# GpSimd in place of VectorE for the low parts of the last four items of w_in

**Trace summary.** One profiled execution on the slowest core, in us unless ns is written; L12 is line 12 of the kernel. 1 busy time (PEld: TensorE's weight loads), 2 busy tenths in 40 slices (PEclk: granted clock), 3 DMA queues, 4 the chain that ended last, 5 costly groups with the idle time before them and its releaser, 6 DMA issues. The chain is left out here.

```text
span 2293.5 us, 45770 instructions
## 1 busy us (share of the span) xinstructions
PE 2232.6 (97%) x18056; PEld 2099.5 (92%) x18056; DVE 1628.1 (71%) x3097; ACT 1040.6 (45%) x1694; POOL 107.8 (5%) x46
## 2 busy tenths in 40 slices
PE   7999999999999998999899999999999999999998
PEld 7999789999999887999889988999999999888887
DVE  5665768765865575876586667689789975777776
ACT  5443455443544455544363334444444444333333
POOL 0000000000000000000000000078200000000000
PEclk9999999999999998999999998999999999999999
DMA  5564534564556442556332215445444445555554
GB/s 189 175 200 132 173 120 157 175 200 141 168 175 201 136 149 72 182 186 211 119 129 66 90 61 193 157 148 183 147 139 139 142 154 178 191 192 190 192 191 155
DMA packets 99627, 361.08 MB, mean 157 GB/s; under 512 B 11496, under 2 KB 15736, under 8 KB 99328
## 3 DMA queue, kind: packets, MB, share of 16 engines
q1 hardware_dynamic: 99456, 358.65, 47.7%
HBM read 357.55 MB, written 1.05 MB: 156 GB/s over the span
## 5 line engine op out<-in xcount | busy, mean ns | idle before, releaser
L985 DVE TENSOR_TENSOR w_lo<-ring,w_hi 128x1024 fp32r<-128x1024 f32 (+1 forms) x304 | 396.8, 1307 | 216.0 <-ACT w_hi L781 215.3
L781 ACT ACTIVATE w_hi<-ring 128x1024 fp32r<-128x1024 f32 (+1 forms) x304 | 340.7, 1125 | 365.9 <-PE ps L468 333.2
L468 PE MATMUL ps<-x_hi,w_hi 128*128 128x272 f32 (+1 forms) x1568 | 453.1, 289 | 0.9 <-issue 0.3
L468 PE MATMUL ps<-x_hi,w_lo 128*128 128x272 f32 (+1 forms) x1568 | 449.5, 287 | 0.0
L468 PE MATMUL ps<-x_lo,w_hi 128*128 128x272 f32 (+1 forms) x1568 | 447.7, 286 | 0.0
L468 PEld LDWEIGHTS ps<-x_hi,w_hi 128*128 128x128 f32 x1568 | 295.1, 188 | 3.3 <-issue 1.3
L468 PEld LDWEIGHTS ps<-x_lo,w_hi 128*128 128x128 f32 x1568 | 295.3, 188 | 0.1
L468 PEld LDWEIGHTS ps<-x_hi,w_lo 128*128 128x128 f32 x1568 | 294.7, 188 | 0.0
L243 ACT ACTIVATE v_gated_hi<-ring 128x1024 fp32r<-128x1024 f32 x128 | 135.8, 1061 | 213.1 <-PE ps L3104 213.1
L2845 PE MATMUL ps<-tok_hi,u_mid_hi 128*128 128x256 f32 x704 | 204.5, 290 | 0.0
L468 PE MATMUL ps<-hidden_hi,w_hi 128*128 128x272 f32 (+1 forms) x704 | 201.3, 286 | 0.0
(11 more groups left out here) (499 smaller groups left out, 5140.9 us busy)
## 6 DMA issues: line engine op xcount, KB each, us to landing
ring<-in_gate_up SPq DMA_DIRECT2D x176, 512.0 KB, 3.3
ring<-in_peer_v SPq DMA_DIRECT2D x128, 512.0 KB, 3.3
ring<-in_down SPq DMA_DIRECT2D x64, 704.0 KB, 4.1
ring<-in_peer_u_mid SPq DMA_DIRECT2D x88, 512.0 KB, 3.3
ring<-in_w_in SPq DMA_DIRECT2D x46, 512.0 KB, 3.3
ring<-in_peer_u_early SPq DMA_DIRECT2D x40, 512.0 KB, 3.3
ring<-in_project SPq DMA_DIRECT2D x32, 512.0 KB, 3.6
ring<-in_na_qk SPq DMA_DIRECT2D x16, 512.0 KB, 4.1
```

The costliest lines, as they stand in the source:

```text
L468: mm = nc.tensor.matmul(ps[:, bank, 0:ntok], parts[left][:, slot, t * P:(t + 1) * P], rhs[right][:, k, 0:ntok], start=start and n == 0, st ...
L781: A.activation(parts[0][:, n % SLOTS, 0:width[n]], ring[:, n % SLOTS, 0:width[n]], ACT.Copy).then_inc(hi_done.sem, 1)
L985: V.tensor_tensor(parts[1][:, n % SLOTS, 0:width[n]], ring[:, n % SLOTS, 0:width[n]], parts[0][:, n % SLOTS, 0:width[n]].bitcast(F32), ALU ...
```

**Old kernel.**

- median of 3 runs: 2290.24 us
- profiled execution: 2295.25 us, its span 2293.5 us
- TensorE busy, share of the span: 97%
- VectorE busy: 71%
- ScalarE busy: 45%
- GpSimd busy: 107.8 us in 46 instructions (5%)
- low parts of w_in on VectorE (line 2100), 43 of them: 1217 ns each (median)
- stretch of the change: about 1348 to 1388 us of the span

**Computes.**

```python
h = _rmsnorm(x, norm1_g[l])
z = h @ w_in[l]                                  # (256 x 1024) @ (1024 x 46 tiles of 128)
y_rw = _rwkv7(z[..., :RW_COLS], ...)             # ends in a norm of each head over its 64 values
y_ml = _mlstm(z_ml, ...)                         # ends in a norm of each head over its 128 values
gate = jax.nn.sigmoid((z_gate + gate_b[l]).astype(F32))
merged = gate[:, :, 0, :] * (y_rw @ p_rw[l]) + gate[:, :, 1, :] * (y_ml @ p_ml[l])
```

**Modification.** VectorE stops making low parts at item 42. GpSimd gets a program in this stage, which waits until VectorE has made all earlier low parts, and then makes those of items 42 to 45 with the same subtraction, each as soon as ScalarE has made the high part.

```diff
+POOL_FROM = 42
...
             def split_lo(n):
-                if n >= w.n:
+                if n >= POOL_FROM:
                     return
                 dve.wait_ge(hi_done.sem, w.first + n + 1)
                 V.tensor_tensor(parts[1][:, n % N_SPLIT, :], ring[:, n % SLOTS, 0:D], parts[0][:, n % N_SPLIT, :].bitcast(F32),
...
+        def pool_program(pool):
+            pool.wait_ge(lo_done.sem, w.first + POOL_FROM)
+            for n in range(POOL_FROM, w.n):
+                pool.wait_ge(hi_done.sem, w.first + n + 1)
+                pool.tensor_tensor(parts[1][:, n % N_SPLIT, :], ring[:, n % SLOTS, 0:D], parts[0][:, n % N_SPLIT, :].bitcast(F32),
+                                   ALU.subtract).then_inc(lo_done.sem, 1)
+
...
+            @block.gpsimd
+            def _(pool):
+                pool_program(pool)
```

**After the run.** About level: a run takes 0.18% more time than it did.

The changed kernel takes 2295.17 us (median of 12 runs, 2290.84 to 2297.68) against 2290.73 us of the kernel before beside it (12 runs, 2288.00 to 2292.09). The ratio is 1.0018, 95% interval 1.0011 to 1.0025: slower by 4.1 us, between 2.5 and 5.7.

A forecast was written before the change was run, and what follows sets the result against it. TensorE was taken to bound the kernel, waiting once for VectorE's norm of the first mixer's result. Nothing removed from the path, 2.3 us added by GpSimd's hold: 2290.2 + 2.3 = 2292.5 us, range 2289.9 to 2295.3.

The forecast's parts named there:

- one hold: Ahead of the turns, GpSimd's subtraction for item 44 holds VectorE's L2355 about 2.3 us, passed through the chain to TensorE.
- The relief: Four VectorE subtractions of some 1.2 us, items 42 to 45, lie off the path to L2262: nothing removed.
- The rival of operations with an input in PSUM: Item 43's low part holds the last mixing step too, another 2.3 us, 2294.9 us in all; slower by over 0.2%: 0.19.
- The earlier transfers: Transfers released by the third low part start earlier, but the next stage does not wait for them: no gain.
- the pass-on: The hold's 2.3 us go through the serial chain to L2262 and TensorE, adding 2.3 us to the time.

**Why the prediction was right, and which term was too small.**

The forecast was that nothing is gained from VectorE's four subtractions, and that GpSimd's subtraction for item 44 delays the work TensorE waits for by 2.3 us, which pass on to the time in full. The change measured 2295.17 us against 2290.73 beside it.

**The main cause is one hold.** VectorE's operations with two inputs in SBUF wait for a GpSimd subtraction that started just ahead of them. The GpSimd subtraction for item 44 ran from 1362.22 to 1364.61 us, and a 128x8 operation of the second mixer's norm, started at 1362.28, took 2.36 us in place of 0.17. The serial chain behind it passed that on, and TensorE's turn of the normed results started 14.20 us behind VectorE's subtraction of the first mixer's mean in place of 12.01. With only that one subtraction on GpSimd the kernel took 2294.3 us against 2292.1 before; with the other three there it took 2288.8; with all four there, but this one started behind the norms, 2292.4. The forecast named this operation and 2.3 us, and the profile shows 2.2. These are half of the 4.4 us; the other half follows from the delay itself, as told below.

The Trainium skill (SBUF — State Buffer, Who interferes with whom) says that a VectorE instruction with two SBUF inputs contends with a GpSimd instruction that reads SBUF, and that the one issued first keeps the shared ports for its whole length. This trace agrees, with 2.36 us against 0.17.

**The relief was worth nothing there, as forecast.** Four subtractions of 1.2 us went from VectorE. When they were cut to one column and nothing was put in their place, the first turn still started 12.01 us behind that subtraction of the mean, and the kernel took 2291.1 us against 2292.1, with an interval that includes no change (3.2 us faster to 0.9 slower). They had lain where VectorE waited for TensorE or ScalarE, or behind the chain.

**The rival of operations with an input in PSUM did not come.** The forecast put a slower end at 2294.9 us (2292.5 and another 2.3 make 2294.8), for the case that operations with one input in PSUM are held too. The measured time lies near it, but the mechanism is absent. The second GpSimd subtraction ran from 1356.41 to 1358.81 us beside a copy out of PSUM and two products with one input there; they took 0.43 and 0.61 us, as before. The same page and section of the Trainium skill says that a VectorE instruction with at most one SBUF input, outside its two-port modes, does not contend; the trace agrees, with these two times.

**The earlier transfers were worth nothing, as forecast.** The next stage's first item was requested at 1364.6 us in place of 1375.0, but ScalarE began on it only at 1390.7, when TensorE's sequencer left the stage (1388.2 before).

**What was too small is the pass-on.** The forecast took 2.3 us of delay to be 2.3 us of time, with TensorE's work behind the wait of fixed length; from the turn to the next stage it took 17.0 to 20.0 us in the ten profiles. The change measured 4.4 us by the medians (2.5 to 5.7 by the interval of the ratio) and 4.3 us a second time (1.6 to 5.7). A delay of 2.25 us made by VectorE itself at the same place, without GpSimd, measured 4.6 us (2.7 to 7.3). So the same delay costs about 4 us here by the medians, whoever makes it. That the time still lies inside the predicted range, 0.1 us below its upper end, is in part luck, since the second half of the cost was not in the sum.

The likeliest reason for the second half is the clock: TensorE falls to 1.2 GHz in the wait, and the low stretch lasted 6.8, 13.7 or 17.1 us in the profiles with the wait unfilled, up to 12.6 us of it with TensorE at work. In the profiles without GpSimd work there, a stretch of 6.8 us cost nothing against none (17.2 us from the turn to the next stage with either); one of 13.7 or 17.1 us cost 1.5 to 2.8. The mean granted clock of an execution was 0.9871 with the change and 0.9873 with the delay against 0.9885 before, by estimate some 6 us more at half clock (0.0012 to 0.0014 x 2290 / 0.5, with about 3 us of uncertainty), 2.2 of them in the longer wait. With the wait filled by matmuls in both kernels they differed by 1.8 us. Against it, filling the wait did not make the kernel before faster (2290.7 us against 2290.9), as it should have if the longer stretches were usual there. A low stretch of 6.8 us was also seen with the delay, though in the execution with the highest clock of its nine. How often each length comes in each kernel was not measured, so this second half stays open.

**What to carry to other kernels.**

Before work goes from VectorE to GpSimd, list VectorE's operations with two inputs in SBUF that will run beside it: each can wait for a whole GpSimd instruction, however short it is itself. Work that is moved off an engine helps only where the next wait ends on that engine, and the moved work belongs where the held operations are off the path; here a start some 12 us later brought the time back to that of the kernel before (2292.4 us against 2292.1, uncertain by 2 us). A delay ahead of a TensorE wait should be priced above its own length, since by the medians it cost about twice that here.

**What the runs showed of the hardware that was not expected.**

Which operation is held hangs on less than 0.1 us. In the changed kernel GpSimd started 0.06 us ahead of the 128x8 operation, which took 2.36 us; with item 44 alone on GpSimd, VectorE started 0.02 us ahead, and that operation took 0.17 us but the 128x1024 product behind it 3.08 in place of 1.22. The turn was late by 2.19 and 1.85 us.

The low stretch of TensorE's clock that began in the same wait was 6.8, 13.7 or 17.1 us long from profile to profile, and the stretch from the first turn to the next stage took 17.2 to 20.0 us with it, against 17.2 with no low stretch there.
